# Queries before keys and values, and the query norm moved into the exponentials of a window attention

## The diff under test

The first norm covers the latents alone (256 tokens). The context's load moves behind the first two query items, and the table of the mask band behind the first modulation copies. The eight query tiles come first, on the latents; between them ACT squares the context, TensorE sums, and DVE scales and splits it. A query tile is copied with its gain and rotated without its norm: the squares of all query heads are summed into one small tile (tokens on partitions, 32 columns), one root and one reciprocal of it follow, and the result enters as the `scale` of each exponential, while the maximum is multiplied by its negative. The keys then come in two halves of 256 columns each, and the values in four blocks. The attention waits for the keys' first part at its start and for the rest later. Beside it, the split of the short convolution's first weight item moves from ahead of its norm's residual to behind its norm, and the semaphores of the two feed-forward layers are shared. The parts of the diff that only renumber or rename are left out.

```diff
+QKV_GROUPS = {2: 2, 6: 3}
+QKV_ORDER = (2, 3, 4, 5, 0, 1)
 ATT_GROUPS = {0: 4, 2: 5, 3: 6, 5: 7, 6: 8}
 NORM_GROUPS = {1: 9, 2: 10, 3: 11}
-RUNS = [("ada", 0, 8), ("qkv", 0, 4), ("ada", 8, 4), ("qkv", 4, 2), ("ada", 12, 24), ("win_out", 0, 4), ("ada", 36, 4), ("up0", 0, 22),
+RUNS = [("ada", 0, 8), ("qkv", 2, 2), ("ada", 8, 4), ("qkv", 4, 2), ("qkv", 0, 2), ("ada", 12, 24), ("win_out", 0, 4), ("ada", 36, 4), ("up0", 0, 22),
...
 H_UPDATES = dict(win_out=8, down0=16, sc_out=24, down1=32, w_out=40, moe=48, ple=56)
-NORMS = [dict(T=TT, shift=True, ready=None), dict(T=T, shift=True, ready=H_UPDATES["win_out"]),
...
-        aT_hi = placed("aT_hi", aT_at, KC * TT)[:].rearrange("p (c t) -> p c t", c=KC)
-        aT_lo = placed("aT_lo", ring_at + 4 * (CELLS + 4) * CELL, KC * TT)[:].rearrange("p (c t) -> p c t", c=KC)
+        ctx_hi = placed("ctx_hi", aT_at + 4 * KC * T, KC * T)[:].rearrange("p (c t) -> p c t", c=KC)
+        ctx_lo = placed("ctx_lo", A_at + 4 * 2048, KC * T)[:].rearrange("p (c t) -> p c t", c=KC)
+        ctx_f = A[:, 2048:2048 + KC * T].rearrange("p (c t) -> p c t", c=KC)
...
         rt = A[:, 9216:10240].rearrange("p (b t) -> p b t", b=2)
+        rq, nrq, nsink, q_rt = rstd[:, 0:32], rstd[:, 32:64], rstd[:, 64:80], rstd[:, 96:128]
...
             sp.dma_start(hT[:, :, 0:T], x_d).then_inc(h_in, 16)
-            sp.dma_start(hT[:, :, T:TT], ctx_d).then_inc(h_in, 16)
             for name, base, items in RUNS[:RUNS.index(("w_in", 0, 11))]:
                 run(name, base, items)
+                if (name, base) == ("qkv", 2):
+                    sp.dma_start(hT[:, :, T:TT], ctx_d).then_inc(ctx_in, 16)
...
-                    pool.wait_ge(qk_rope, 3 * (t + 1))
+                    pool.wait_ge(qk_rope, 24 + 3 * (t + 1))
+                    pool.wait_ge(k_scaled, t + 1)
                     for g in range(2 * t, 2 * t + 2):
...
-                act.dma_start(tab[:], tab_d).then_inc(consts_in, 16)
+                act.dma_start(tab[:, 0:TAB["band"][0]], tab_d[:, 0:TAB["band"][0]]).then_inc(consts_in, 16)
...
                     ada_copy(g)
-                for k in range(2):
+                act.dma_start(tab[:, TAB["band"][0]:], tab_d[:, TAB["band"][0]:]).then_inc(consts_in, 16)
+                for k in QKV_ORDER[:2]:
                     round_item("qkv", k)
...
-
-                for t in range(10):
+                def ctx_square(c):
+                    if c >= 4:
+                        act.wait_ge(ctx_sum, c - 3)
+                    act.activation(sq4[:, c % 4, :], hT[:, c, T:TT], ACT.Square).then_inc(ctx_sq, 1)
+
+                def ctx_rounds(*chunks):
+                    for c in chunks:
+                        act.wait_ge(ctx_scaled, c + 1)
+                        act.activation(ctx_hi[:, c, :], ctx_f[:, c, :], ACT.Identity, bias=mod[:, c, 1:2]).then_inc(ctx_rounded, 1)
+
+                def query(t):
                     act.wait_ge(qk_proj, t + 1)
                     if t >= 2:
                         act.wait_ge(qk_ss, t - 1)
-                    act.activation(sq[:, t % 2, 0:qk_width(t)], qk_bank(t), ACT.Square).then_inc(qk_sq, 1)
-                    if t >= 1:
-                        root(t - 1)
-                    if t in (1, 2, 3, 5):
-                        round_item("qkv", {1: 2, 2: 3, 3: 4, 5: 5}[t])
+                    act.activation(q_sq[:, t % 2, :], qk_bank(t)[:, 0:T], ACT.Square).then_inc(qk_sq, 1)
+                    act.activation(qall[:, t, :], qk_bank(t)[:, 0:T], ACT.Copy, scale=qg[:]).then_inc(q_gained, 1)
+
+                def key_squares(j):
+                    act.wait_ge(qk_proj, 9 + j)
+                    act.activation(sq[:, j, :], qk_bank(8 + j), ACT.Square).then_inc(qk_sq, 1)
+
+                def key_root(j):
+                    act.wait_ge(qk_ss, 9 + j)
+                    act.activation(rt[:, j, :], ps[:, (3, 1)[j], :], ACT.Sqrt, bias=eps[:, 0:1]).then_inc(k_root, 1)
+
+                for t in range(8):
+                    query(t)
+                    if t % 2:
+                        round_item("qkv", QKV_ORDER[t // 2 + 2])
+                    if t == 0:
+                        act.wait_ge(ctx_in, 16)
+                        for c in range(4):
+                            ctx_square(c)
                     if t == 1:
-                        act.wait_ge(v_proj, 1)
-                        for k in range(4):
-                            act.activation(vall[:, k, :], ps[:, 6 + k // 2, (k % 2) * 256:(k % 2 + 1) * 256], ACT.Copy).then_inc(v_ready, 1)
+                        for c in range(4, 8):
+                            ctx_square(c)
+                    if t == 2:
+                        act.wait_ge(ctx_sum, 8)
+                        act.activation(rstd[:, T:TT], ps[:, 6, 0:T], ACT.Sqrt, bias=eps[:, 0:1]).then_inc(ctx_root, 1)
+                    if t in (3, 4, 5):
+                        ctx_rounds(*{3: (0, 1), 4: (2, 3, 4), 5: (5, 6, 7)}[t])
                     if t in QKV_GROUPS:
                         ada_copy(QKV_GROUPS[t])
-                root(9)
+                act.wait_ge(qk_ss, 8)
+                act.activation(q_rt, ps[:, 2, 0:32], ACT.Sqrt, bias=eps[:, 0:1]).then_inc(q_root, 1)
+                key_squares(0)
+                key_root(0)
+                key_squares(1)
+                key_root(1)
+                for k in range(4):
+                    act.wait_ge(v_proj, 2 * (k // 2) + 2)
+                    act.activation(vall[:, k, :], ps[:, 6 + k // 2, (k % 2) * 256:(k % 2 + 1) * 256], ACT.Copy).then_inc(v_ready, 1)
...
                         for s in range(2):
                             L = winL(c, b)[:, s, :]
-                            act.activation(L, L, ACT.Exp, bias=st[:, 4 + 2 * b + s:5 + 2 * b + s],
+                            at = 4 * c + 2 * s + b
+                            act.activation(L, L, ACT.Exp, bias=st[:, 4 + 2 * b + s:5 + 2 * b + s], scale=rq[:, at:at + 1],
...
             ffn(0)
-            round_item("sc_in", 0)
-            norm(2, before=lambda: round_item("sc_in", 1))
+            norm(2, before=lambda: first_two("sc_in"))
...
                     dve.tensor_tensor(dst, dst, rope_tmp[:, b, :], ALU.add).then_inc(qk_rope, 1)
 
-                for t in range(10):
-                    b = t % 2
-                    if t in (1, 2, 4, 6):
-                        split_item("qkv", {1: 2, 2: 3, 4: 4, 6: 5}[t])
-                    dve.wait_ge(qk_root, t + 1)
-                    dve.reciprocal(rt[:, b, 0:qk_width(t)], rt[:, b, 0:qk_width(t)]).then_inc(qk_inv, 1)
-                    dve.wait_ge(qk_inv, t + 1)
-                    dst, gain = (kn[:, t, :], vec("k_gain")) if t < 2 else (qall[:, t - 2, :], qg[:])
-                    dve.scalar_tensor_tensor(out=dst, in0=qk_bank(t), scalar=gain, in1=rt[:, b, 0:qk_width(t)],
-                                             op0=ALU.mult, op1=ALU.mult).then_inc(qk_scaled, 1)
-                    if t >= 1:
-                        rope(t - 1)
+                def ctx_scale(*chunks):
+                    for c in chunks:
+                        dve.scalar_tensor_tensor(out=ctx_f[:, c, :], in0=hT[:, c, T:TT], scalar=ag[:, 0, c, 1:2], in1=rstd[:, T:TT],
+                                                 op0=ALU.mult, op1=ALU.mult).then_inc(ctx_scaled, 1)
+
+                def ctx_rest(*chunks):
+                    for c in chunks:
+                        dve.wait_ge(ctx_rounded, c + 1)
+                        dve.scalar_tensor_tensor(out=ctx_lo[:, c, :], in0=ctx_f[:, c, :], scalar=mod[:, c, 1:2], in1=ctx_hi[:, c, :].bitcast(F32),
+                                                 op0=ALU.add, op1=ALU.subtract).then_inc(ctx_split, 1)
+
+                def key(j):
+                    dve.wait_ge(k_root, j + 1)
+                    dve.reciprocal(rt[:, j, :], rt[:, j, :]).then_inc(k_inv, 1)
+                    dve.wait_ge(k_inv, j + 1)
+                    dve.scalar_tensor_tensor(out=kn[:, j, :], in0=qk_bank(8 + j), scalar=vec("k_gain"), in1=rt[:, j, :],
+                                             op0=ALU.mult, op1=ALU.mult).then_inc(k_scaled, 1)
+
+                dve.wait_ge(consts_in, 48)
+                for t in range(1, 9):
+                    if t % 2 == 0:
+                        split_item("qkv", QKV_ORDER[t // 2 + 1])
+                    rope(t - 1)
+                    if t == 3:
+                        dve.wait_ge(ctx_root, 1)
+                        dve.reciprocal(rstd[:, T:TT], rstd[:, T:TT]).then_inc(ctx_inv, 1)
+                        dve.wait_ge(ctx_inv, 1)
+                        ctx_scale(0, 1)
+                    if t == 4:
+                        ctx_scale(2, 3, 4)
+                        ctx_rest(0, 1)
+                    if t == 5:
+                        ctx_scale(5, 6, 7)
+                        ctx_rest(2, 3, 4)
+                    if t == 6:
+                        ctx_rest(5, 6, 7)
                     if t - 1 in QKV_GROUPS:
                         modulation(QKV_GROUPS[t - 1])
```

(151 more changed lines are left out.)

137 lines of the change are left out of this document (63 added, 74 removed).

## What the kernel has to compute

```python
def modulate(x, shift, scale):
    return x * (1 + scale) + shift

def qkv_heads(a, w_qkv, q_norm, k_norm, n_heads, n_kv, hd):
    q, k, v = jnp.split(a @ w_qkv, [n_heads * hd, (n_heads + n_kv) * hd], axis=-1)
    q = rms_norm(split_heads(q, n_heads, hd), q_norm)   # 16 heads of 64
    k = rms_norm(split_heads(k, n_kv, hd), k_norm)      # 4 heads of 64
    v = split_heads(v, n_kv, hd)
    return q, k, v

# latents: a_lat = modulate(rms_norm(x), ...), context: a_ctx = modulate(rms_norm(ctx), ...)
q, k, v = qkv_heads(a_lat, ...)
_, kc, vc = qkv_heads(a_ctx, ...)
q, k = apply_rope(q), apply_rope(k)
s = q @ concat(k, kc).T * hd ** -0.5, masked to |i - j| <= 128 on the latent keys
m = maximum(s.max(-1), sink)
e = exp(s - m)
o = e / (e.sum(-1) + exp(sink - m)) @ concat(v, vc)
```

## Where the time went without the edit

| what | value |
|---|---|
| median of 3 runs | 2097.38 us (2094.52 to 2099.12) |
| the profiled execution's own time | 2099.33 us |
| its span | 2097.6 us |
| PE busy | 1912.3 us (91%) |
| DVE busy | 738.9 us (35%) |
| ACT busy | 589.4 us (28%) |
| share of the last-ending chain: PE, DMA, DVE, ACT | 49%, 29%, 12%, 7% |
| mean granted TensorE clock | 0.953 of full speed |
| DMA, mean over the span | 283 GB/s |

### One profiled run, no edit

One profiled execution on the slowest core, in us unless ns is written; L12 is line 12 of the kernel. 1 busy time (PEld: TensorE's weight loads), 2 busy tenths in 40 slices (PEclk: granted clock), 3 DMA queues, 4 the chain that ended last, 5 costly groups with the idle time before them and its releaser, 6 DMA issues.

```text
span 2097.6 us, 30491 instructions
## 1 busy us (share of the span) xinstructions
PE 1912.3 (91%) x11998; PEld 1301.7 (62%) x11998; DVE 738.9 (35%) x1555; ACT 589.4 (28%) x1042; POOL 47.9 (2%) x64
## 2 busy tenths in 40 slices
PE   5879999999999999997799999999999999999967
PEld 2654689998979998965644444443444444444436
DVE  3565177645457745364311111111111011101124
ACT  3236255434245535354211111110111111111123
POOL 0100001000001100000000000000000000000000
PEclk8879999999999999988699999999999999999988
DMA  8246665445455553400589999999999999999950
GB/s 353 90 192 250 232 225 181 177 161 201 145 217 181 181 185 124 149 1 32 222 367 422 422 422 422 422 422 421 422 422 421 422 422 422 422 422 422 422 242 21
DMA packets 83793, 592.62 MB, mean 283 GB/s; under 512 B 9120, under 2 KB 11680, under 8 KB 12032
## 3 DMA queue, kind: packets, MB, share of 16 engines
q1 hardware_dynamic: 83424, 589.77, 70.0%
q10 hardware_dynamic: 288, 1.71, 0.2%
HBM read 590.39 MB, written 1.05 MB: 282 GB/s over the span
## 4 chain that ended last, share of the span: by engine, by line
PE 49%; DMA 29%; DVE 12%; ACT 7%; issue 3%; SPq 1%; ACTq 0%; DVEq 0%
DMA ring<-in_experts 26%; PE ps L1907 15%; DVE wd_lo L958 5%; ACT wd_hi L617 4%; PE ps L1522 4%; PE ps L1518 4%; PE ps L1519 3%; PE ps L1504 3%; PE ps L1895 2%; PE ps L1575 2%; PE ps L1700 2%; PE ps L1701 2%; PE ps L1706 2%; DMA ring<-in_weights 2%; PE ps L1550 1%
## 5 line engine op out<-in xcount | busy, mean ns | idle before, releaser
L1907 PE MATMUL ps<-ring,A 128*64 128x512 f32 x3168 | 700.8, 596 | 51.9 <-ACT A L876 31.7
L1907 PEld LDWEIGHTS ps<-ring,A 128*64 128x64 f32 x3168 | 247.9, 137 | 481.1 <-issue 481.1
L1416 DVE TENSOR_TENSOR A<-ps,W 128x512 f32<-128x512 f32 x66 | 45.4, 688 | 794.1 <-PE ps L1933 794.1
L1518 PE MATMUL ps<-aL_hi,wd_hi 128*128 128x256 f32 x1152 | 302.0, 297 | 15.6 <-DVE aL_lo L991 13.1
L958 DVE TENSOR_TENSOR wd_lo<-ring,wd_hi 128x2048 fp32r<-128x2048 f32 x103 | 236.2, 2297 | 193.2 <-ACT wd_hi L617 193.2
L1519 PE MATMUL ps<-aL_lo,wd_hi 128*128 128x256 f32 x1152 | 293.1, 290 | 0.0
L1518 PEld LDWEIGHTS ps<-aL_hi,wd_hi 128*128 128x128 f32 x1152 | 228.1, 198 | 26.9 <-issue 14.8
L1519 PEld LDWEIGHTS ps<-aL_lo,wd_hi 128*128 128x128 f32 x1152 | 229.6, 199 | 0.2
L617 ACT ACTIVATE wd_hi<-ring 128x2048 fp32r<-128x2048 f32 x103 | 195.9, 1905 | 108.1 <-PE ps L1706 76.7
L868 ACT ACTIVATE A<-ps 128x512 f32<-128x512 f32 x66 | 39.4, 598 | 485.5 <-PE ps L1907 485.5
L1522 PE MATMUL ps<-aL_hi,wd_lo 128*128 128x256 f32 x1152 | 167.0, 289 | 4.3 <-DVE wd_lo L958 4.3
(11 more groups left out here) (280 smaller groups left out, 1881.8 us busy)
## 6 DMA issues: line engine op xcount, KB each, us to landing
ring<-in_experts SPq DMA_DIRECT2D x396, 1024.0 KB, 19.9
ring<-in_weights SPq DMA_DIRECT2D x162, 1024.0 KB, 5.0
tab<-in_tables ACTq DMA_DIRECT2D x1, 1296.0 KB, 7.9
hT<-in_x SPq DMA_DIRECT2D x1, 1024.0 KB, 9.5
hT<-in_ctx SPq DMA_DIRECT2D x1, 1024.0 KB, 11.8
out<-aT SPq DMA_DIRECT2D x1, 1024.0 KB, 3.9
A<-in_tables SPq DMA_DIRECT2D x1, 548.0 KB, 5.8
small<-in_small ACTq DMA_DIRECT2D x1, 377.0 KB, 3.5
```

Of the source, the lines that this page charges most:

```text
L1518: pe.matmul(out, wd_hi[:, b, c, cols], a_hi[:, c, :], start=(c == 0), stop=False)
L1907: mm = pe.matmul(ps[h * CAP:(h + 1) * CAP, bank, :], x[:, k + c, :], w[:, c, h], start=(first and c == 0), stop=(last and c == 3))
```

## Expected

The prediction took a chain of latencies as the bound, DVE pacing TensorE until the first scores and TensorE after the change; 14 + 5 - 3 = 16 us gained, a little more possible, gave 2080 us, range 2067 to 2091.

## Measured

New time over old: 0.9876, so faster.

The changed kernel took 2070.47 us (median of 4 runs, 2068.81 to 2072.22), beside 2096.29 us of the kernel before (4 runs): ratio 0.9876, 95% interval 0.9859 to 0.9893, so 26 us or 1.2% faster.

The account below looks back on a forecast made before the run.

Parts of the forecast that it names:

- The start: Up to the first rest pass: scaling about 4 us earlier, 256 tokens in about 8 us instead of 14, rest pass 10 us earlier.
- The projection stage: First rest pass to first scores: TensorE sets the pace instead of DVE, 79 us, scores near 124, 14 us earlier.
- The terms read from rows: In the projections: eight query tiles, four key halves and four value blocks 46 us, two modulation groups with their turns 9.
- The estimated terms: In the projections: sums and rotations 18 us, low clock at the start 5, stray waits 3.
- sums and rotations: TensorE's work in the projections besides tile products and modulation groups, put at 18 us by estimate.
- the half clock at the start: TensorE at low clock at the start of the projections, put at 5 us.
- the 3 us of stray waits: Scattered TensorE waits in the projections, put at 3 us.
- The attention's start at full clock: First three score blocks, at half clock before (3.79 us against 1.92 later), should save about 5 us with TensorE busy ahead.
- The short convolution's item: Split of its first item (2.29 us) and its rounding now lie behind the norm: 2 to 3 us lost.
- The extra small DVE operations: In the attention: four small DVE operations per head pair, where there were two, should hide behind TensorE.
- The strongest case against: Late context load holds TensorE in the second query tile, later modulation groups take back the attention's gain: about 2099 us.

## Afterwards

### Why the prediction was right in direction and too small

The forecast was 2080 us with a range of 2067 to 2091; measured were 2070.5. The direction and the range held; the expected gain of 16 us was 26.

**Main cause.** TensorE no longer stands in the projection stage, and that stage starts earlier. The stage reaches from the first tile's rest pass (the pass with the weight's rest, which closes the tile) to the attention's first scores. It took 82.7 us before, with TensorE busy for 68.6, and 68.4 after, with TensorE busy throughout: 14.0 us of idle time went away. Its start moved by 11.4 us (55.2 to 43.9). Of the idle time, 9.1 us had been waits for DVE around the rotations, which stood behind the reciprocal and scaling of each tile, and about 5 us waits for weight items that were rounded and split late.

Two parts of the change carry this together. With the query norm alone folded into the exponentials, in the old order, the stage kept 8.2 us of idle time; with the per-tile norms put back into the new order it had 5.1; only both together brought it to nothing. In time, the per-tile norms put back cost 8.2 of the 26 us (2078.7 us), and the context's load and the whole table ahead again cost 3.3 (2073.8). The folded norm alone, in the old order, gained 3.5 (2092.65 us). The 22 us between that kernel and the changed one belong to the new order, the narrower first norm, the loads and the moved split together; how they divide between the order and the narrower norm is open, as no run has one without the other. A kernel with the value products ahead of the key tiles took 2082.9 us, 12.4 more than the changed one. That isn't the old order, so the 12.4 us are no share of the 26; they show that the last key tile's chain (root, 3.36 us of reciprocal, scaling, rotation) needs something running behind it.

The traces flatter the change somewhat: they lie 30.6 us apart and the medians 25.8. A kernel with the same code as the changed one up to the attention's output product reached that product 3.8 us later in its trace.

**The start: right.** The prediction had 1.5 MB taken out of the way of the modulation weights, scaling about 4 us earlier, and a norm over 256 tokens in 8 us instead of 14, together 10 us at the first rest pass. The trace shows scaling 6.2 us earlier, scaling and splitting of the activations in 8.9 us (32.7 to 41.5) instead of 14.1 (38.8 to 52.9), and the rest pass 11.4 us earlier. With the loads put back scaling started at 37.9 us instead of 32.7, so the loads are 5.2 of the 6.2. At the rest pass that leaves some 6.5 us of the 11.4 for the narrower norm (48.7 with the loads back against 55.2 before), which is read from traces; no run undid it by itself.

**The projection stage: mechanism right, size wrong.** The prediction said that DVE set the pace before, with a reciprocal, a scaling and a rotation for each tile, and that TensorE would after; it put the stage at 79 us, the scores at 124. It took 68.4 and they started at 112.3, with TensorE busy throughout. What it said of the kernel before is true of 9.1 of the 14.0 us of idle time; the other 5 or so were waits for weight items. The terms read from rows held: sixteen tile products of 24 matmuls at 0.96 us for eight, 46 us, and two modulation groups with their turns, 8.8 us against 9. The estimated terms did not: sums and rotations, put at 18 us, are 13 (eight query sums at 0.34, ten rotations at 0.54, the context's sums 2 x 1.73, the keys' 2 x 0.86); the half clock at the start, put at 5, is about 2, as the clock was at full from 47.7 us on; and of the 3 us of stray waits only the one for the first split, 1.4 us, came, ahead of the stage's first matmul. The three were all put too high, the sums and rotations most, and made 11 us of error together. That is about the 9.5 us by which the time was put too high. The errors of the other steps (1.4 us at the start and 6 at the short convolution the same way, 1 at the attention the other way) are read from the traces, which lie 4.8 us further apart than the medians, and about cancel with that; so it is in part luck that this one stage matches the error of the whole.

**The attention's start at full clock: right in kind, less in size.** It was to save 5 us, since TensorE would be busy ahead of it. The first two score blocks took 1.99 us each instead of 3.79, but the third was at 3.68 again, after 3 us waits of TensorE between the head pairs. The attention up to its output product went from 89.5 to 85.6 us, 3.9 saved; in three other kernels with the same attention and TensorE busy ahead of it (one with the loads ahead again, one with the short convolution's split ahead again, one with DVE work added) it took 87.0 to 87.1 us, so 2.5 is as good a figure. Wherever TensorE stood ahead of the scores, the saving was lost: 90.6 us with the keys last of all, 90.0 with the norm folded in the old order. The granted clock from the scores on was 0.57 before (137.9 to 160), 0.92 after (112.3 to 134) and 0.65 with the keys last (120.9 to 142), between its two levels of 1.2 and 2.4 GHz. The Trainium skill, "TensorE: Matmul & The Clock Gate", section "What's actually happening", says that the throttled state is the default and activity releases it; the traces agree, with the same block of eight at 3.79 or 1.94 us.

**The short convolution's item: wrong in sign.** The prediction took the move of its rounding and split behind the norm as a loss of 2 to 3 us, by the 2.29 us of the split alone. What it missed is what DVE did before: it stood 7.1 us for the item's rounding, which itself waited for the load, and with it the residual, which needs nothing of that item. The residual came 67.3 us after the first down matmul before and 62.0 after the move; with the split put back it came after 67.0. Behind the norm some 2 us are given back, and 3.1 us net stay in the stretch up to the short convolution's output product (158.3 us with the split back, 155.2 after the move). In the time of the whole the piece is too small to be told from nothing (2071.7 against 2070.5).

**The extra small DVE operations: hidden only in part.** They were to hide behind TensorE. A head pair has two more of them, each at about 0.2 us, and TensorE's first waits for DVE's maxima between the score blocks grew from 2.9 us to 3.3 and 3.1; up to the output product these waits come to 8.4 us where they were 7.3, so about 1 us shows. With the norm folded alone, where the blocks ran at half clock as before, the waits were 3.3 and 3.1 us as well, so it is the operations and not the clock. The exponentials with a per-partition scale take 0.80 us instead of 0.71. The Trainium skill, "ScalarE: Activation LUTs", section "What ACT_TABLE_LOAD costs", gives 93 ns for each such operand, and the 90 ns here agree. The attention still got shorter, as its start at full clock gave back more.

**The strongest case against: did not occur.** A late context load would have held TensorE in the second query tile. The context was there when ACT turned to it, at 46.6 us right after the first query's copy, and TensorE did its sums without a wait.

### What to carry to other kernels

Add the busy time of the engine that should bound a stage and compare it with the stage's length: 68.6 of 82.7 us said that some 14 could be had, which no sum of estimates had shown. That it fitted to 0.2 us is luck, as the busy time itself moves with the clock and with the work put into the stage: it was 63.4 us with the norm folded alone, at a mean granted clock of 0.97 instead of 0.89. End a stage with the work whose results nobody needs at once, so that the last tile's chain of root, reciprocal and scaling runs behind it; the other way round this kernel took 12 us more, 8.6 of them at the start of the scores and the rest in the stage behind, which ran at a lower clock. And look for in-order engines that stand for a load ahead of work that doesn't need it: one split item in the wrong place held the residual for 5 us.

### What was not expected of the hardware and the kernel

- Folding the norm alone into the old order gained 3.5 us by the medians (ratio 0.9982, interval 0.9972 to 0.9993), though its trace led by 10.6 us after the attention. Of that lead 2.8 us were there ahead of the first instruction that differs: the granted clock went to full at 54.3 us in one trace and at 61.3 in the other. Whole executions of the kernel before spread from 2091.9 to 2097.9 us on one chip, so a single trace is off by several us from the median in either direction.
- DVE work of about the same amount cost 3.2 us when nobody waited for its results and 8.2 when it was the per-tile norms, at DVE busy times of 54.2 and 55.2 us in the stage.
- Eleven us in which TensorE worked 3.15 us (granted clock 0.73) were followed by 21 us at 0.65: TensorE worked 14.4 of those 21, and the first and third score blocks were at half clock (3.79 and 3.78 us), with waits of about 3 us between the blocks.
